# More gate blocks behind the convolution, and LayerNorm's channel blocks run ahead of their split

### Which function is being tuned?

```python
u = rmsnorm(x, norm_g[0])
a, b, z = jnp.split(u @ w_in_a, 3, axis=-1)          # 1024 -> 3 x 2048 channels
glu = a * jax.nn.sigmoid(b)
y = causal_depthwise_conv(glu, conv_w)               # 31 taps
y = jax.nn.silu(layernorm(y + conv_b, ln_g, ln_b))   # over the 2048 channels
h = x + (y * jax.nn.silu(z)) @ w_out_a               # 2048 -> 1024
...
# gate of the per-layer embedding, shared keys and values, dilated attention of layer 1
...
```

### What was edited?

Twelve `z` blocks trail the convolution in place of 10, so 4 in place of 6 stand between the `a` and `b` blocks; 7 stand ahead of the statistics as before, and 5 in place of 3 behind them. On VectorE and ScalarE, LayerNorm, SiLU and the product with `z` of block `c` come ahead of the split of block `c - 7`. On ScalarE the stores of the late `z` blocks are spread between these steps. The two banks of the `z` blocks are assigned so that the last block is in bank pair 4, which only the third accumulator of the output projection uses.

```diff
@@ -66,8 +66,9 @@
 
 WARM = 18
 LEAD = 3
-TRAIL = 10
-STATS_AT = 3
+TRAIL = 12
+STATS_AT = 5
+BEFORE_HI = 7
 FIRST = 2
 STAT_BEFORE = 2
 AHEAD = 3
@@ -126,7 +127,9 @@
 
 HI_WITH_KEY = {m: [n for n in ACT_HI if B_KQ <= n <= AT_KQ["q", 1, 3] and with_key(n) == m] for m in range(PAIRS)}
 
-TRAIL_LOW = {2 * AHEAD - 1 + i * AHEAD: n for i, n in enumerate(Z_LAST[TRAIL - STATS_AT:])}
+Z_AFTER = Z_LAST[TRAIL - STATS_AT:]
+TRAIL_LOW = {AHEAD + 2 * i: n for i, n in enumerate(Z_AFTER)}
+Z_STEP = {2 * i: n for i, n in enumerate(Z_AFTER[1:-1])}
 LEAD_AT = {AHEAD + (KT * (j + 1) - 1) // LEAD + 2: B_OUTA + PARTS + j for j in range(2 * LEAD - PARTS)}
 
 
@@ -296,7 +299,7 @@
 
 
         GB, GA, GZ = bank(0, 2), bank(2, 2), bank(4, 2)
-        Z_BANKS = (4, 0)
+        LAST_Z = 4
 
         RAW_B, RAW_A = bank(4, 2), bank(6, 2)
         CONV = (psum[:, 6 * BANK:6 * BANK + OWN], psum[:, 7 * BANK:7 * BANK + OTHER])
@@ -370,6 +373,9 @@
         eps_row = SIG[:, 0:NK]
         gained = (raw_g, TMP)
 
+        def z_bank(i):
+            return (GZ, GB)[(TRAIL - 1 - i) % 2]
+
         def vec(col):
             return vecs[:, col:col + 1]
 
@@ -638,14 +644,14 @@
                     add_stat(ones_c[:, :], halves(sum_sq[:, :]), E2, True, True, ln_stat)
                 z = ORDER0[n][1]
                 pe.wait_ge(z_ready, z if i == 0 else z - 1)
-                z_gemm(n, (GZ, GB)[i % 2])
+                z_gemm(n, z_bank(i))
 
 
             pe.wait_ge(z_ready, CT - 1)
             for k in range(CT):
                 pe.wait_ge(yz_lo, k + 1)
                 for m in range(LEAD):
-                    if k == 0 and ACC[m] == Z_BANKS[(TRAIL - 1) % 2]:
+                    if k == 0 and ACC[m] == LAST_Z:
                         pe.wait_ge(z_ready, CT)
                     tile = k * LEAD + m
                     n = B_OUTA + tile // KT
@@ -1030,7 +1036,7 @@
             for i, n in enumerate(Z_LAST[:TRAIL - STATS_AT]):
                 if i == TRAIL - STATS_AT - 1:
                     channel_square(CT - 1)
-                z_out(n, (GZ, GB)[i % 2])
+                z_out(n, z_bank(i))
                 if i < 2:
                     side_products(CT - 1, *STAGES[1 + i])
                 if i == 2:
@@ -1068,22 +1074,30 @@
                 else:
                     act.wait_ge(gemm_done, B_OUTA)
                 act.activation(UK[:, c, :], Y[:, c, :], ACT.Copy).then_inc(yz_hi, 1)
+
+            def z_trail(n):
+                z_out(n, z_bank(Z_LAST.index(n)))
+
+
+            ln_silu(0)
+            z_trail(Z_AFTER[0])
+            for c in range(1, AHEAD):
+                ln_silu(c)
+            for c in range(CT + BEFORE_HI):
+                if c in Z_STEP:
+                    z_trail(Z_STEP[c])
                 if c + 2 < CT:
+                    act.wait_ge(yz_ready, c + 1)
                     z_load(c + 2)
-
-            for i in range(TRAIL - STATS_AT, TRAIL - 1):
-                z_out(Z_LAST[i], (GZ, GB)[i % 2])
-            for c in range(AHEAD):
-                ln_silu(c)
-
-            for c in range(CT):
-                ln_hi(c)
                 if c + AHEAD < CT:
                     ln_silu(c + AHEAD)
-                if c == 1:
-                    z_out(Z_LAST[-1], (GZ, GB)[(TRAIL - 1) % 2])
-                if c + AHEAD in LEAD_AT:
-                    weights_hi(LEAD_AT[c + AHEAD])
+                done = c - BEFORE_HI
+                if done >= 0:
+                    ln_hi(done)
+                    if done == 1:
+                        z_trail(Z_AFTER[-1])
+                    if done + AHEAD in LEAD_AT:
+                        weights_hi(LEAD_AT[done + AHEAD])
             act.dma_start(cos[:, :], cs_in[0]).then_inc(rope_in, 16)
             act.dma_start(sin[:, :], cs_in[1]).then_inc(rope_in, 16)
 
@@ -1404,14 +1418,13 @@
 
             for c in range(AHEAD):
                 ln_norm(c)
-            ln_gate(0)
-            ln_gate(1)
-            for c in range(CT):
+            for c in range(CT + BEFORE_HI):
+                if c < CT:
+                    ln_gate(c)
                 if c + AHEAD < CT:
                     ln_norm(c + AHEAD)
-                ln_low(c)
-                if c + 2 < CT:
-                    ln_gate(c + 2)
+                if c >= BEFORE_HI:
+                    ln_low(c - BEFORE_HI)
 
             def add_square(m, buf, squared, signal):
 
```

### What does the profiler show before the change?

How to read it: one execution, slowest core, us unless ns; L and a number is a source line. 1 busy time by engine, 2 the same in 40 slices (tenths; PEclk the granted TensorE clock), 3 DMA queues, 4 the chain that set the end, 5 groups by cost and what they waited for, 6 DMA issues and landing times.

```text
span 1133.7 us, 13456 instructions; the slowest of 8 cores (1111.7 to 1133.7 us)
## 1 busy us (share of the span) xinstructions
PE 1066.9 (94%) x5062; PEld 884.8 (78%) x5062; DVE 782.1 (69%) x1208; ACT 529.1 (47%) x802; POOL 630.3 (56%) x356
## 2 busy tenths in 40 slices
PE   5899999999999999999789998999999967999997
PEld 4678888888888888888779998997799944666553
DVE  3879897999999999993992118673107878555631
ACT  5663544456454555524441006223136766655533
POOL 1357787879797897949764544544323534343100
PEclk7878888999999999999899999999999988778899
DMA  7402112112111211336452221121211333222540
GB/s 223 138 19 75 51 38 69 40 54 69 51 56 38 69 57 52 111 116 228 143 151 71 66 75 56 56 75 56 74 57 56 93 94 112 74 79 90 185 139 29
DMA packets 28000, 95.95 MB, mean 85 GB/s; under 512 B 3360, under 2 KB 3872, under 8 KB 27808
## 3 DMA queue, kind: packets, MB, share of 16 engines
q1 hardware_dynamic: 22032, 77.33, 22.4%
q10 hardware_dynamic: 5904, 17.76, 4.7%
HBM read 88.79 MB, written 6.29 MB: 84 GB/s over the span
## 4 chain that ended last, share of the span: by engine, by line
PE 79%; DVE 13%; issue 3%; ACT 3%; DMA 2%; POOL 1%; SPq 0%; ACTq 0%; DVEq 0%; POOLq 0%
PE psum L561 58%; PE psum L706 6%; PE psum L742 3%; PE psum L821 3%; PE psum L781 2%; PE psum L805 2%; DVE Y L1399 2%; PE psum L580 2%; DMA W_raw<-in_w 2%; DVE XN L1288 1%; DVE rope_b L1489 1%; PE psum L794 1%; DVE rope_a L1487 1%; ACT prob L1193 1%; DVE YR L1403 1%
## 5 line engine op out<-in xcount | busy, mean ns | idle before, releaser
L440 POOL TENSOR_TENSOR W_lo<-W_raw,W_hi 128x1024 fp32r<-128x1024 f32 x121 | 304.6, 2524 | 233.4 <-ACT W_hi L900 230.9
L561 PE MATMUL psum<-U,W_hi 128*128 128x512 f32 (+1 forms) x1536 | 401.9, 385 | 15.6 <-DVE W_lo L1320 7.2
L561 PEld LDWEIGHTS psum<-U,W_hi 128*128 128x128 f32 x1536 | 282.9, 198 | 72.7 <-issue 12.1
L1374 DVE SCALAR_TENSOR_TENSOR psum<-glu,vecs,psum 128x512 f32<-128x512 f32 (+1 forms) x672 | 331.8, 578 | 0.0
L561 PE MATMUL psum<-U,W_lo 128*128 128x512 f32 (+1 forms) x768 | 232.0, 385 | 0.0
L473 POOL TENSOR_TENSOR part<-part,prod 128x704 f32<-128x704 f32 x112 | 194.3, 1735 | 60.2 <-ACT prod L975 51.0
L561 PEld LDWEIGHTS psum<-U,W_lo 128*128 128x128 f32 x768 | 141.5, 198 | 26.7
L975 ACT ACTIVATE prod<-glu,vecs 128x512 f32<-128x512 f32 x224 | 115.2, 578 | 78.4 <-POOL part L473 78.3
L561 PE MATMUL psum<-UK,W_hi 128*128 128x352 f32 x512 | 117.0, 330 | 15.4 <-ACT TMP L989 6.3
L900 ACT ACTIVATE W_hi<-W_raw 128x1024 fp32r<-128x1024 f32 x91 | 93.9, 1055 | 50.1 <-PE psum L561 43.0
L561 PEld LDWEIGHTS psum<-UK,W_hi 128*128 128x128 f32 x512 | 89.0, 193 | 18.3 <-ACT TMP L989 6.6
(11 more groups left out here) (201 smaller groups left out, 1560.3 us busy)
## 6 DMA issues: line engine op xcount, KB each, us to landing
W_raw<-in_w SPq DMA_DIRECT2D x122, 512.0 KB, 3.6
W<-in_w SPq DMA_DIRECT2D x18, 512.0 KB, 5.5
z_dram<-TMP ACTq DMA_DIRECT2D x16, 352.0 KB, 2.3
cos<-z_dram ACTq DMA_DIRECT2D x8, 352.0 KB, 3.2
sin<-z_dram ACTq DMA_DIRECT2D x8, 352.0 KB, 3.4
H<-in_xkT ACTq DMA_DIRECT2D x1, 2816.0 KB, 11.8
XF<-in_xT ACTq DMA_DIRECT2D x4, 512.0 KB, 12.5
XF<-in_xT SPq DMA_DIRECT2D x4, 512.0 KB, 16.2
```

What stands on the lines that cost most here:

```text
L440: pool.tensor_tensor(W_lo[:, n % PARTS, :], W_raw[:, n % RAWS, :], W_hi[:, n % PARTS, :].bitcast(F32), ALU.subtract).then_inc(w_split, 1)
L561: last = pe.matmul(acc[:, to:to + n_cols], w[:, n % PARTS, cols], xs, start=start and j == 0, stop=stop and j == 2)
L1374: step = dve.scalar_tensor_tensor(out=acc if t < MAIN - 1 else last, in0=src, scalar=vec(V_CW + c * TAPS + j), in1=acc if t else first, op ...
```

### How long did it take before?

| | before |
|---|---|
| time, median of 3 runs | 1134.01 us (1129.72 to 1140.1) |
| profiled execution, its own time | 1135.53 us |
| its span, slowest core (7) | 1133.7 us |
| spans of cores 0 to 6 | 1122.5, 1111.7, 1114.2, 1114.9, 1115.6, 1116.0, 1126.0 us |
| mean granted TensorE clock, cores 7 and 1 | 0.932 and 0.968 |
| busy: PE, DVE, ACT, POOL (core 7) | 94%, 69%, 47%, 56% |
| core 7, 100 to 160 us: PE, DVE busy; clock | 60.00, 56.58 of 60 us; 0.81 |
| core 7, 160 to 220 us | 60.00, 52.09 of 60 us; 0.89 |
| core 7, 220 to 280 us | 60.00, 59.23 of 60 us; 1.00 |
| core 1, 100 to 160 us | 60.00, 59.43 of 60 us; 1.00 |
| core 1, VectorE's waits for TensorE ahead of the gated product, 60 to 512 us | 4.7 us in 1 wait |

### What was predicted before the run?

VectorE and TensorE were taken to share the bound ahead of the statistics, TensorE alone behind them. On core 7, 16.8 - 9 - 7 gave about +1 us, hence 1135 us, range 1124 to 1146.

### What happened to the run time?

New time over old: 1.0059, so slower.

The changed kernel took 1138.34 us (median of 20 runs, 1133.45 to 1223.24) where the kernel before took 1134.13 us beside it (20 runs, 1124.62 to 1215.8). The ratio is 1.0059, 95% interval 1.0032 to 1.0087: slower by 0.6%.

A forecast was written before the change was run, and what follows sets the result against it.

The forecast's parts named there:

- no change within 1%: Whole kernel: time stays within 1% of the kernel before, chance 0.76; faster by over 1% 0.11, slower 0.13.
- the sum of +1 us: Core 7's whole time: 16.8 us added behind the statistics, less 9 ahead and 7 of waits, about +1 us.
- Two blocks behind the statistics add 16.8 us: Behind the statistics, where TensorE alone sets the path: two more gate blocks of 8.4 us each add 16.8 us.
- Ahead of the statistics the low-clock core gains 9 us, the cores at full clock less: Convolution: core 7 gains 9 us of VectorE's 16.5 us wait for TensorE; full-clock cores come out about 5 us longer.
- I take 7 us of these 11.2: TensorE's waits ahead of the output projection (6.32 us) and inside it (4.9 us): LayerNorm's lead removes 7 us.
- The way to the faster side: All 12 us of waits ahead of the statistics and 11.2 us behind go: 16.8 - 23.2 = -6.4, near 1127 us.

### Why was the prediction right, and which step of it failed?

I predicted 1135 us with a range of 1124 to 1146 us, and no change within 1% as the likeliest; the kernel took 1138.34 us beside 1134.13 us, a ratio of 1.0059 (1.0032 to 1.0087). The time fits, but in part by luck: the sum of +1 us had two terms wrong in opposite ways, and they cancel only in part.

**The main cause.** Two gate blocks moved from a place where VectorE, not TensorE, set the pace to one where TensorE alone does, and LayerNorm's lead did not take the waits away there as it was to do. On the six cores at full clock (0 to 5), the stretch, that is the time from the start of the LayerNorm statistics to the end of the first part of the output projection (its first three accumulators), grew from 91.5-92.0 to 111.8-113.3 us, while the statistics started only some 7 us earlier. With the two blocks moved alone, LayerNorm's order as before, these cores' stretch was 106.6 to 107.3 us: some 15 of the 21 us are the blocks, the other 5 to 6 us the order. With the same 12 blocks trailing but only three of them behind the statistics, it was 91.5 to 91.9 us again; yet the statistics then started 6 us later, and the stretch ended 6 us later, than before. So most of the cost, 6 of the 7.5 us that these cores lost with the blocks moved alone, comes from the blocks leaving the convolution, on whichever side of the statistics they then stand.

**Two blocks behind the statistics add 16.8 us.** Near enough right: with the blocks moved alone the stretch grew by 15.2 us, as TensorE's wait for the last block's SiLU also fell from 6.3 to 4.8 us.

**Ahead of the statistics the low-clock core gains 9 us, the cores at full clock less.** Too small for both. I had put the cores at full clock some 5 us later in the end; with the blocks moved alone they were 7.5 us later, with the whole change 13 us. At the same low clock (0.81 and 0.90 between 100 and 220 us) core 7 started the statistics 14.0 us earlier with the blocks moved alone; VectorE's waits for TensorE account for 6.5 us of that (16.5 to 10.0 us). Cores at full clock gained 7 us, though VectorE had hardly waited for TensorE there. The traces show where that came from: in a channel block with a gate block beside it, and in the first and the last block, VectorE's first two operations, which read both inputs from SBUF, take 4.6 us (4.0 in the last block) in place of 1.08. Timeline of VectorE before, core 2, three channel blocks:

```profile
135.51 4.62 DVE L1374 SCALAR_TENSOR_TENSOR psum<-glu,vecs,part 128x512 f32<-128x512 f32 x2
163.10 1.08 DVE L1374 SCALAR_TENSOR_TENSOR psum<-glu,vecs,part 128x512 f32<-128x512 f32 x2
187.40 4.61 DVE L1374 SCALAR_TENSOR_TENSOR psum<-glu,vecs,part 128x512 f32<-128x512 f32 x2 [0.16 <-POOL part L473]
```

The same three blocks after, core 5:

```profile
136.54 1.08 DVE L1388 SCALAR_TENSOR_TENSOR psum<-glu,vecs,part 128x512 f32<-128x512 f32 x2
160.83 4.61 DVE L1388 SCALAR_TENSOR_TENSOR psum<-glu,vecs,part 128x512 f32<-128x512 f32 x2 [0.16 <-POOL part L479]
188.42 1.08 DVE L1388 SCALAR_TENSOR_TENSOR psum<-glu,vecs,part 128x512 f32<-128x512 f32 x2
```

These are channel blocks 2, 3 and 4: before, blocks 2 and 4 have a gate block beside them, after, block 3 has. Over all 16 blocks 8 pairs were long before and 6 after, and 2 x 3.5 = 7 us is the gain. GpSimd was busy throughout each of these 14 long pairs, with a weight split at the start of 12 of them, and idle during all 18 short ones (core 2 before, core 5 after). Timeline of GpSimd before, core 2, around the pairs at 135.51 and 163.10 us:

```profile
135.38 2.40 POOL L440 TENSOR_TENSOR W_lo<-W_raw,W_hi 128x1024 fp32r<-128x1024 f32 x1
137.75 4.01 POOL L473 TENSOR_TENSOR part<-part,prod 128x704 f32<-128x704 f32 x2
...
165.51 3.57 POOL L473 TENSOR_TENSOR part<-part,prod 128x704 f32<-128x704 f32 x2 [6.79 <-ACT prod L975]
```

The Trainium skill, "SBUF — State Buffer", section "Who interferes with whom", says that a VectorE instruction with two SBUF inputs contends with a GpSimd instruction that reads SBUF; this trace agrees, with 4.6 against 1.08 us. On core 7 these pairs took 43.4 us in all before and 37.7 us with the blocks moved alone, 5.7 us of its 14.0.

**"I take 7 us of these 11.2".** This is the step that failed. The lead (LayerNorm, SiLU and the product with the gate run seven channel blocks ahead of the split) was to remove 7 us of TensorE's waits (6.32 us ahead of the output projection and 4.9 us in it). It removed none: they became 13.5 us on the slowest core of the profile (5.1 and 8.4). The lead alone, with ten trailing blocks, made the first wait 13.3 us and the stretch 104.8 to 106.2 us. I had seen that the first split would come late, since ScalarE takes late gate blocks ahead of the loads of the gates (VectorE waited 15.2 us for these loads), but not what stands between two splits. ScalarE's high part of a block stands in its queue behind the SiLU of a block ten further on; that SiLU waits for VectorE's normalisation; and VectorE then waits 1.72 us for the high part. Such a step takes 4.2 us (two splits on VectorE started at 540.43 and 544.64 us) where TensorE needs 2.9 us a block. A split on GpSimd that waits for the last gate block held up one step by 4 us more. With that split put behind the centring the stretch fell to 108.2-109.9 us; with ScalarE's high part put ahead of the SiLU as well, an undisturbed step took 2.4 us, the stretch 102.3 to 103.5 us, and the kernel 1130.09 us beside 1137.22 us (ratio 0.9957, 0.9913 to 1.0001, so no gain that is clear of noise). With ScalarE's order as in the change, a lead of 4 in place of 7 made the waits 14.4 us and the stretch 113.1 to 115.4 us, so the length of the lead was not the fault.

**Why 13 us on six cores became 4 us in the time** (0.6%, or 7 us, by the ratio). The time is the slowest core's. Before, that was a core at the lower clock, whose statistics started at 509.5 us in place of 496 to 499; such a core gains twice as much ahead of them (14.0 against 7 us, with the blocks moved alone), because TensorE sets the pace of the convolution there for part of the time. In the profile of the whole change no core ran at that clock in this stretch, but the spans of the executions that the ratios use bear it out. Cores 6 and 7 with a mean clock of 0.925 to 0.95 (core 7's was 0.932 in the profile before) had a median span of 1126.6 us before (30 spans, measured beside the experiments) and 1134.6 us after (16): 8 us longer. At 0.95 and above they had 1116.0 us before (12) and 1130.0 us after (14): 14 us longer; cores 0 to 5 came out 12 us longer. So the sum for the core at the lower clock, +1 us, came out near +8 us.

**The way to the faster side**, 1127 us if all waits ahead of the statistics and behind them go, was not reached; the one kernel near it, 1130.09 us, needed another order on ScalarE and GpSimd.

### What carries over to other kernels?

Ask of each place which engine sets the pace there: filler work for one engine costs little in a stretch that another engine paces (here 3.5 us of 8.4 us a block, through GpSimd), and its full length where its own engine is alone. When steps of a pipeline run ahead on two queues that each go in order, put the step that the other engine waits for in front of the one that itself waits; otherwise a longer lead only moves the waits. Judge small changes by a stretch on undisturbed cores too, since the slowest core may be slow for another reason: here it showed 4 us of 13.

### What did the runs show of the hardware?

A pair of VectorE operations with both inputs in SBUF took 4.6 us in place of 1.08 us beside GpSimd's work, while the 672 operations of the convolution with one input in PSUM took 331.8 us before (core 7) and 331.9 us after (core 5). After the idle time of 5.14 us TensorE's granted clock was at its lower level (0.50, which is 1.2 GHz) and then back. Stretches of the profile after, core 5 (us, busy us of PE, PEld (weight loads), DVE, ACT and POOL with their instructions, granted clock, DMA share, GB/s):

```profile
530.00:536.50 6.50, 6.28 (x37) 5.22 (x36) 2.45 (x3) 1.54 (x2) 5.57 (x3) 1.00 0.87 225
541.40:545.00 3.60, 3.57 (x12) 3.43 (x12) 1.88 (x3) 2.04 (x3) 0.00 (x0) 0.50 0.37 105
545.00:550.00 5.00, 4.81 (x25) 4.23 (x24) 1.33 (x2) 1.20 (x2) 3.73 (x2) 0.88 0.49 150
```

So a wait of this length costs more than itself: the pairs of matmuls behind it, at 542 us, start 0.59 us apart, those at 547 us 0.32 us.
